# Dilated attention on TensorE: the products with the values of keys 16 apart, moved to two PSUM banks of their own

## The edit

The 16 value products of a head's distance-16 classes are no longer made twice (once a half, with 32 columns, added into bank `4 + f`), but once a head with 64 columns each (step `PC`, behind the values of `(f, b) == (0, 5)`), into banks 2 and 3. The scores and the sample's products take turns in banks 0 and 1. At the end of a half, a copy of the 32 x 16 columns of that half is made from banks 2 and 3 into a new SBUF tile `oS`, in the order of the queries, by ScalarE for half 0 and by VectorE for half 1; VectorE adds bank `4 + f` to it and multiplies the sum by `R_`. The load of the tenth output weight (`k == 9`), which lies on `oS`, waits for the last `oA`.

```diff
--- before.py
+++ after.py
@@ -105,6 +105,8 @@
         if n >= 4:
             h, f, b = pvs[n - 4]
             steps.append(("PV", h, f, b))
+            if (f, b) == (0, 5):
+                steps.append(("PC", h))
             if b == 5:
                 later.append((n + 1, ("norm", h, f)))
                 if f == 1 and h % 2 == 1 and h // 2 + 2 < 4:
@@ -528,6 +530,7 @@
     EX = [[at("EX%d%s" % (i, x), CV + 16960 + i * 2048 + j * 1024, [128, 512], BF16) for j, x in enumerate("AB")]
           for i in range(2)]
     qc = [at("qc%d" % i, TMP + 8192 if i == 0 else CV + 21056, [128, 1024], BF16) for i in range(2)]
+    oS = at("oS", CV + 23104, [128, 512], F32)
     ao_s = at("ao_s", TMP + 10240, [8, 512], BF16)
     oA = at("oA", XO, [128, 8, NT], BF16)
 
@@ -557,7 +560,7 @@
     S_BANK = {}
     for kind, *key in ATT:
         if kind in ("S", "sS", "sO", "sT"):
-            S_BANK[(kind, key[0])] = len(S_BANK) % 4
+            S_BANK[(kind, key[0])] = len(S_BANK) % 2
     BANDS = [tuple(s[2:]) for s in ATT if s[0] == "S" and len(s) == 5]
     E_OF = {item: EP[i % 6] for i, item in enumerate(BANDS)}
     E_OF.update({(h, x): EX[h % 2]["AB".index(x)] for h in range(8) for x in "AB"})
@@ -665,6 +668,8 @@
                 pool.wait_ge("att", "pv", 7, 1, 5)
                 pool.wait_ge("em", 7, 1, 4)
                 pool.wait_ge("qc", 7)
+            elif k == 9:
+                pool.wait_ge("oA", 7, 1)
             pool.h.dma_start(out=pc[WO_SLOT[k]], in_=woutP_d[k]).then_inc(*M.up16("pc%d" % WO_SLOT[k], "wo", k))
 
 
@@ -878,12 +883,6 @@
                         ex = EX[h % 2][j].rearrange("p (r x) -> p r x", r=8)
                         mm = pe.h.matmul(cls(banks[db])[:, 8 * j:8 * j + 8, :], val[:, 1, :], ex[:, :, 32 * f:32 * f + 32],
                                          start=False, stop=(j == 1))
-                    mm.then_inc(*M.up("att", "dn", h, f))
-                    pe.wait_ge("v16_%d" % (h // 2 % 2), h // 2)
-                    for r in range(16):
-                        x0 = r % 8 * 64 + 32 * f
-                        mm = pe.h.matmul(cls(banks[ob])[:, r, :], v16[h // 2 % 2][:, r, h % 2 * 128:(h % 2 + 1) * 128],
-                                         EX[h % 2][r // 8][:, x0:x0 + 32], start=False, stop=(r == 15))
                     held[ob] = ("oA", h, f)
                     held[db] = ("lnd", h, f)
                 else:
@@ -896,8 +895,20 @@
                     for rel, i0, i1 in SEGS[b]:
                         j = 8 + 4 * f + rel
                         mm = pe.h.matmul(banks[ob][:, i0 * 128:i1 * 128], VN[:, j, h * 128:(h + 1) * 128],
-                                         e[:, i0 * 128:i1 * 128], start=(b == 0), stop=False)
+                                         e[:, i0 * 128:i1 * 128], start=(b == 0), stop=(b == 4 and i1 == 4))
                 mm.then_inc(*M.up("att", "pv", h, f, b))
+            elif kind == "PC":
+                h = key[0]
+                take(2)
+                pe.wait_ge("em", h, "B")
+                pe.wait_ge("v16_%d" % (h // 2 % 2), h // 2)
+                for r in range(16):
+                    mm = pe.h.matmul(banks[2 + r // 8][:, r % 8 * 64:r % 8 * 64 + 64],
+                                     v16[h // 2 % 2][:, r, h % 2 * 128:(h % 2 + 1) * 128],
+                                     EX[h % 2][r // 8][:, r % 8 * 64:r % 8 * 64 + 64], start=True, stop=True)
+                mm.then_inc(*M.up("att", "pc", h))
+                held[2] = ("oA", h, 1)
+                held[3] = ("oA", h, 1)
             elif kind == "sS":
                 h = key[0]
                 bi = S_BANK[("sS", h)]
@@ -1064,9 +1075,13 @@
                     .then_inc(*M.up("ep", *item))
             elif kind == "norm":
                 h, f = key
-                act.wait_ge("att", "dn", h, f)
+                act.wait_ge("att", "pv", h, f, 5)
                 if (h, f) != (0, 0):
                     act.wait_ge("oA", h - (f == 0), 1 - f)
+                if f == 0:
+                    act.wait_ge("att", "pc", h)
+                    oc = psum[:, 2:4, :].rearrange("p b (r x) -> p x (b r)", r=8)[:, 0:32, :]
+                    act.h.copy(out=oS.rearrange("p (x r) -> p x r", r=16), in_=oc).then_inc(*M.up("oSa", h))
                 act.h.activation(out=R_, in_=banks[6 + f], func=AF.Ln).then_inc(*M.up("lnd", h, f))
                 act.wait_ge("lnd", h, f)
                 act.h.activation(out=R_, in_=R_, func=AF.Exp, scale=-1.0).then_inc(*M.up("rd", h, f))
@@ -1231,8 +1246,17 @@
             elif kind == "norm":
                 h, f = key
                 dve.wait_ge("att", "pv", h, f, 5)
+                dve.wait_ge("att", "pc", h)
+                if (h, f) != (0, 0):
+                    dve.wait_ge("oA", h - (f == 0), 1 - f)
+                if f:
+                    oc = psum[:, 2:4, :].rearrange("p b (r x) -> p x (b r)", r=8)[:, 32:64, :]
+                    dve.h.tensor_copy(out=oS.rearrange("p (x r) -> p x r", r=16), in_=oc).then_inc(*M.up("oSd", h))
+                dve.wait_ge("oSd" if f else "oSa", h)
+                dve.h.tensor_tensor(out=oS, in0=banks[4 + f], in1=oS, op=ALU.add).then_inc(*M.up("oS2", h, f))
+                dve.wait_ge("oS2", h, f)
                 dve.wait_ge("rd", h, f)
-                dve.h.tensor_tensor(out=oA[:, h, f * 512:(f + 1) * 512], in0=banks[4 + f], in1=R_, op=ALU.mult) \
+                dve.h.tensor_tensor(out=oA[:, h, f * 512:(f + 1) * 512], in0=oS, in1=R_, op=ALU.mult) \
                     .then_inc(*M.up("oA", h, f))
             elif kind == "sS":
                 h = key[0]
```

## The computation

```python
DILATED_PATTERNS = ((128, 1), (512, 4), (2048, 16))   # (window, dilation)

def dilated_band_attention(q, k, v, dil, band):
    # residues(t): positions split into dil classes by stride; with_prev: (previous, current) block of 128 keys
    ...
    s = jnp.einsum('brnqhd,brnkhd->brnhqk', qb, kk) * ATTN_SCALE
    ...
    mask = (delta >= 0) & (delta <= band) & (kpos >= 0)
    s = jnp.where(mask[:, None], s, -jnp.inf)
    lse = jax.nn.logsumexp(s, axis=-1)
    p = jnp.exp(s - lse[..., None])
    o = jnp.einsum('brnhqk,brnkhd->brnqhd', p, vv)
    ...
    return o, lse

def combine_patterns(outs, lses):
    w = jax.nn.softmax(jnp.stack(lses), axis=0)
    return jnp.einsum('pnth,pnthd->nthd', w, jnp.stack(outs))

def block_out(x, o_attn, c, w_out, ln1_g, ln1_b, w_up, w_down, ln2_g, ln2_b):
    n, t = x.shape[0], x.shape[1]
    mixed = jnp.concatenate([o_attn.astype(x.dtype).reshape(n, t, D_ATTN), c], axis=-1)
    z = jnp.einsum('nte,ed->ntd', mixed, w_out)
    h = layer_norm(DN_ALPHA * x + z, ln1_g, ln1_b)
    f = jnp.einsum('ntf,fd->ntd', jnp.square(jax.nn.relu(jnp.einsum('ntd,df->ntf', h, w_up))), w_down)
    return layer_norm(DN_ALPHA * h + f, ln2_g, ln2_b)
```

## Baseline

| what | value |
|---|---|
| median of 3 runs | 1529.47 us (1528.94 to 1530.73) |
| profiled execution, its own time | 1528.19 us |
| its span, on the slowest core (core 6) | 1527.0 us |
| spans of all cores | 1516.9 to 1527.0 us |
| PE, DVE, ACT, POOL busy over the span | 95%, 70%, 34%, 31% |
| attention stage on core 6 | about 434 to 537 us |
| 497 to 510 us: PE, DVE, ACT busy; granted clock | 12.42, 8.30, 9.73 us of 13; 1.00 |
| 510 to 523 us: PE, DVE, ACT busy; granted clock | 13.00, 8.26, 10.71 us of 13; 1.00 |
| 484 to 497 us: PE, DVE, ACT busy; granted clock | 10.19, 3.81, 5.27 us of 13; 0.74 |

### One profiled run, no edit

How to read it: one execution, slowest core, us unless ns; L and a number is a source line. 1 busy time by engine, 2 the same in 40 slices (tenths; PEclk the granted TensorE clock), 3 DMA queues, 4 the chain that set the end, 5 groups by cost and what they waited for, 6 DMA issues and landing times.

```text
span 1527.0 us, 32733 instructions; the slowest of 8 cores (1516.9 to 1527.0 us)
## 1 busy us (share of the span) xinstructions
PE 1456.7 (95%) x12036; PEld 1121.6 (73%) x12036; DVE 1062.4 (70%) x1486; ACT 517.8 (34%) x1060; POOL 468.6 (31%) x526
## 2 busy tenths in 40 slices
PE   4999999999998999899999998999999999999995
PEld 2666556888656666566888887888888888885675
DVE  0399999999855645864966756658567575683875
ACT  0211222342586822554033051150330512403665
POOL 5000000000021033433515515427255263452342
PEclk9999999999999999899999999999999999999998
DMA  9995894346599892565455557557565575594122
GB/s 140 157 159 89 146 169 101 91 113 119 89 138 156 158 193 69 118 100 80 74 81 86 84 93 118 86 85 148 89 121 98 97 132 91 111 161 75 65 82 79
DMA packets 93275, 169.50 MB, mean 111 GB/s; under 512 B 26256, under 2 KB 64560, under 8 KB 92608
## 3 DMA queue, kind: packets, MB, share of 16 engines
q0 software_dynamic: 52752, 114.41, 48.6%
q1 hardware_dynamic: 40368, 53.01, 13.7%
HBM read 259.46 MB, written 39.12 MB: 196 GB/s over the span
## 4 chain that ended last, share of the span: by engine, by line
PE 86%; DMA 5%; issue 3%; ACT 2%; DVE 2%; POOL 1%; DVEq 0%; ACTq 0%; POOLq 0%
PE ps L1499 41%; PE ps L746 24%; PE ps L1432 7%; PE ps L1415 5%; PE ps L1458 3%; DMA xo_s<-xo 3%; DMA vc<-cvP 2%; PE ps L777 1%; DVE acc L1658 1%; PE ps L852 1%; PE ps L898 1%; POOL xo_s L583 1%; PE ps L891 0%; ACT cB L1568 0%; PE ps L859 0%
## 5 line engine op out<-in xcount | busy, mean ns | idle before, releaser
L1707 DVE TENSOR_TENSOR acc<-ps,acc 128x516 f32<-128x516 f32 x328 | 225.8, 693 | 69.3 <-PE ps L1499 63.0
L1112 DVE SCALAR_TENSOR_TENSOR cacc<-u_ext,pch_s,cacc 128x1062 f32<-128x1062 bf16 x210 | 264.5, 1320 | 1.1
L746 PE MATMUL ps<-xo_s,slots 128*128 128x344 bf16 (+2 forms) x1248 | 186.0, 311 | 0.0
L746 PEld LDWEIGHTS ps<-xo_s,slots 128*128 128x128 bf16 x1248 | 122.0, 98 | 63.6 <-issue 0.4
L1586 ACT COPY sb<-ps 128x516 f32<-128x516 f32 x72 | 42.0, 584 | 367.6 <-PE ps L1499 367.6
L1351 POOL TENSOR_TENSOR ln_Q<-ln_Q,ln_g 128x344 f32<-128x344 f32 (+3 forms) x105 | 93.1, 886 | 152.1 <-ACT ln_g L1542 149.3
L591 POOL DMA_DIRECT2D slots<-winP x34 | 18.2, 576 | 358.7 <-PE ps L746 358.7
L1499 PE MATMUL ps<-hidden,pc 128*128 128x258 bf16 x896 | 118.8, 274 | 8.0 <-issue 3.9
L1499 PE MATMUL ps<-hidden,dsum 128*128 128x258 bf16 x896 | 117.6, 273 | 0.4 <-DVE acc L1701 0.4
L1499 PE MATMUL ps<-dT,pc 128*128 128x258 bf16 x896 | 117.2, 273 | 0.0
L1684 DVE TENSOR_TENSOR sb<-ps,sb 128x516 f32<-128x516 f32 x72 | 49.9, 693 | 96.2 <-PE ps L1499 96.2
(11 more groups left out here) (196 smaller groups left out, 2839.6 us busy)
## 6 DMA issues: line engine op xcount, KB each, us to landing
pc<-wupP POOLq DMA_DIRECT2D x64, 512.0 KB, 6.5
pc<-wdnP POOLq DMA_DIRECT2D x64, 512.0 KB, 7.0
slots<-winP POOLq DMA_DIRECT2D x34, 512.0 KB, 10.8
xr<-xTP SPq DMA_DIRECT2D x24, 344.0 KB, 4.3
pc<-woutP POOLq DMA_DIRECT2D x16, 512.0 KB, 14.3
ks<-ck SPq DMA_DIRECT2D x8, 1020.0 KB, 11.3
vs<-cv SPq DMA_DIRECT2D x8, 1020.0 KB, 16.5
koutT<-kst SPq DMA_DIRECT2D x24, 172.0 KB, 5.9
```

The lines of the kernel that those rows point to most:

```text
L746: mm = pe.h.matmul(out, l, r, start=(i == 0), stop=(i == n - 1))
L1112: dve.h.scalar_tensor_tensor(out=o, in0=i_, scalar=pch[:, ch, j:j + 1], in1=o, op0=ALU.mult, op1=ALU.add).then_inc(*M.up("tap", ch, j))
L1707: op = dve.h.tensor_tensor(out=a, in0=pp, in1=a, op=ALU.add)
```

## On the chip

The edit hardly moved the run time (+0.30%).

The changed kernel takes 1535.75 us (median of 11 runs, against 1530.26 us for 11 runs of the kernel before on the same chips). The ratio is 1.0030 with a 95% interval of 1.0019 to 1.0041, so the change makes the kernel slower by 2.9 to 6.3 us. (The medians come with a few disturbed runs among them; the ratio leaves those out.)

A forecast was written before the change was run, and what follows sets the result against it. TensorE was taken to set the pace where the change acts, except at one transfer. Losses of 1.3 + 4.9 less 1 us of clock gave 5.2 us slower: 1534.5 us, range 1528 to 1541, with 0.65 chance of slower.

The forecast's parts named there:

- The saving: Value products on TensorE: sixteen of 64 columns cost about what sixteen of 32 do, saving 0.47 us a head, 3.8 in all.
- The added passes: Per head, one more ScalarE pass of about 0.6 us and three more VectorE passes of about 0.69 us or less.
- New stalls of 1.7 us a head: TensorE in attention, with two banks between it and the other engines: 1.7 us of new stalls a head, overlaps allowed for.
- The wait for the sample's scaling: Scores at 479.77 us would wait for the sample's output scaling, ending 480.46: 0.7 us, more with VectorE's new work.
- The wait behind half 0's reciprocal: Scores begun at 479.11 us would wait for the exponential behind a reciprocal: 0.2 us, with the copy 0.8.
- the 0.2 us read from the old timeline: Wait of scores begun at 479.11 us for an exponential ending at 479.30, before the copy is counted: 0.2 us.
- A net loss of 1.2 us a head: Attention heads: 1.7 us of new stalls against 0.47 saved, 1.2 us net loss a head.
- The three pieces of the stage: Loss of 1.3 us before the transfer's issue, 3.6 absorbed under the transfer, 4.9 behind it less about 1 of clock.
- The wait for the transfer absorbs the loss of three heads: TensorE's 5.1 us stand before the sample's values would absorb the 3.6 us lost by three heads under the transfer.
- The clock, and the piece behind the stand: Four heads behind the transfer lose 4.9 us; a shorter stand gives back about 1 us of full clock.

## Afterwards

### Why the prediction came out right

The main cause of the outcome: score products had two PSUM banks in turn where they had four, while the engines that empty these banks got more to do before each release. TensorE waited 1.6 us before score products in the attention stage, and 15.2 us after the change. The saving of the change, 3.8 us of products, stayed real and was outweighed.

What each part costs is seen best in a stretch of 2.5 heads in which TensorE doesn't wait for the sample's values and its granted clock is 1.00: 29.82 us before, 33.38 after. With two banks alone it took 32.24 us (+1.0 us a head), with the added passes alone 30.60 (+0.3 a head), with the products halved alone 28.63 (-0.5 a head). That sums to +0.8 us a head; all together cost +1.4. So the two banks are the largest part: 1.0 us a head without the passes, and an estimated 1.6 with them (33.38 us less the 29.41 that the passes and the saved products add up to behind four banks). The passes cost 1.1 us a head behind two banks and 0.3 behind four. Over the whole stage (medians of the cores) the same runs gave +2.2, +0.6 and -2.5 us, and all together +6.3. All are smaller in size than eight times the price of a head, as a loss takes the place of, and a gain adds to, the time in which TensorE stands before the sample's values (3.9 us before the change, none after) and what it then works at the lower clock.

Point by point:

- **The saving.** Sixteen products of 64 columns were to cost what sixteen of 32 cost, 0.47 us. The chain of waits has 0.47 us for sixteen products of 64 columns (at 456.98 us, for one). With half of the products left out of the kernel before, it took 0.9973 of its time, about 4.1 us less; the 3.8 us foreseen lie inside the interval of 1.5 to 6.6 us.
- **The added passes.** 0.6 us for ScalarE's copy, 0.69 us or a little less for VectorE's: measured 0.58 us, and 0.68, 0.69 and 0.69 us.
- **New stalls of 1.7 us a head.** The wait before score products grew by 13.6 us in 8 heads: 1.7 us a head. The total was right, its parts less so, and their errors cancelled by luck. The wait for the sample's scaling was put at 0.7 us a head, and more with VectorE's new work. It was 4.4 / 8 = 0.55 us with that work and 1.7 / 8 = 0.2 us with two banks alone. In four heads of the changed kernel it was 0.65 to 0.82 us; in the other four it came 1.2 us behind another stall and was 0.35 us, so there the earlier stall had taken part of it. The wait behind half 0's reciprocal was put at 0.8 us. It was 0.80 us already with two banks and no copy, and 1.29 us with the copy where no other stall came shortly before it. So the 0.2 us read from the old timeline, to which the copy was added, was too low.
- **A net loss of 1.2 us a head.** From the sample's score products of the first head to those of the fourth it was 1.4 us a head. Between those of the sixth and the eighth head, 18 steps or 1.5 heads apart, the kernel before took 17.91 us on the cores where no wait for a transfer fell between them, and the changed one takes 19.87: 1.3 us a head.
- **The three pieces of the stage.** Predicted were +1.3 us before the sample's scores of the first head, 0 under the transfer of the sample's values, and +4.9 with 1 us of clock back behind it, so +3.9. Medians of the cores: 13.5 to 14.8 (+1.3), 39.9 to 41.5 (+1.6), 49.8 to 52.6 us (+2.8). The middle missed by 1.6 us upward and the end by 1.1 downward, so it is partly luck that the sum of 5.2 us came out inside the measured 2.9 to 6.3. (Added to 1529.47 us it gives 1534.7; 1534.5 was put down.)
- **The wait for the transfer absorbs the loss of three heads.** Before the change TensorE stood for 5.1 us before the sample's values on the slowest core, and this was to hide 3.6 us. The step was read from one core and holds only for it and one other. On the two cores with the longest stand (5.1 and 5.5 us) the piece under the transfer went from 41.8 and 42.2 to 41.5 us. On the core with the shortest (1.8 us) it went from 36.5 to 41.5. All eight cores now take 41.5 us, so the transfer no longer sets that piece. The metric is the slowest core, and in the profiled execution the slowest core (1527.0 us) had one of the two long stands, which is why the step served. The core with the longest stand was the fifth slowest (1520.5 us), so this too is partly luck.
- **The clock, and the piece behind the stand.** Before the change, on the slowest core, TensorE stood for 5.1 us until 486.8 us. The granted clock fell to 0.50, the lower of its two levels, at 486.5 us and was 1.00 again at 493.3, with TensorE busy all the time from 486.8 on: from 486.8 to 496 us its mean was 0.65, up to 3.2 us lost. The other cores lost 1.7 to 2.9 us in this piece, and the median of all is 2.2. In the changed kernel seven cores have 1.00 there throughout. (In the first piece seven cores of the changed kernel have 3.4 us at 0.50, against two before; the core without it was no faster, 15.0 us against 13.8 to 14.9.) So the clock gave back about 2 us (3.2 on the slowest core) and not 1. The piece grew by 2.8 us all the same, so the loss in it before the clock's part is 5.0 us by the medians, as forecast (4.9), and 2.7 + 3.2 = 5.9 us from slowest core to slowest core. The clock's term was the one set too low.

Not all of the loss shows as a wait. On core 0, whose mean clock from the first score product to the end of the stage was 0.98 in both kernels, TensorE's idle time grew by 9.2 us and its busy time fell by 1.0, where 3.8 us of products had gone. I read the 2.8 us between as overlap lost: a score matmul alone has a row of 0.38 us, while back to back such matmuls start 0.22 us apart, and each stall leaves one standing alone. In the stretch of 2.5 heads named above the same shows: TensorE's busy time grew by 0.9 us with two banks alone, and by 0.8 us, the saved products taken off, both in the changed kernel and in the one without the added passes. So this part of the loss comes with the two banks and does not depend on how long the stalls are. That it is lost overlap was worked out from the rows and not tested by a run.

### What to carry to other kernels

Banks taken away from a rotation and work put on the engines that empty it cost more together than the two apart: here 1.0 us and 0.3 us a head alone, and 1.9 us for both (1.4 with 0.5 us of products saved). Where TensorE has a long wait for a transfer in the stage, that wait can take up the loss and make the first look nearly free, so take the price of a change from a stretch without such a wait. Before trading PSUM banks for fewer products, find the longest run of work that the emptying engine does without freeing a bank (here copy, ln and exp, 1.8 us) and see whether the banks left cover it. And read such a wait on every core before counting on it to absorb a loss: here it ranged from 1.8 to 5.5 us.

### What the runs showed of the hardware

A product of 64 columns cost no more here than one of 32: sixteen products of 32 columns took 0.47 us in the kernel before, sixteen of 64 columns take 0.47 us in the changed one, 29.4 ns each. Their rows are alike too; the kernel before, then the kernel after, each over the attention stage (busy, mean ns):

```profile
L885 PE MATMUL ps<-EX0B,v 128*128 128x32 bf16 x64 | 3.2, 193 | 0.0
```

```profile
L906 PE MATMUL ps<-EX0B,v 128*128 128x64 bf16 x32 | 1.6, 193 | 0.0
```

What differs beside the width is where they write. The 32-column products wrote every sixteenth column of a bank, the 64-column products write one run. Other pieces of the chain of waits of the kernel after (start us, length us) show what each kind of write costs:

```profile
448.92 0.40 PE ps L919 x16
...
455.89 0.22 PE ps L893 x2
456.11 0.22 PE ps L897 x2
456.33 0.22 PE ps L857 x2
456.55 0.43 PE ps L884 x2
456.98 0.47 PE ps L906 x16
```

Two products that together write 512 columns in a run take 0.22 us (L893, L897, L857), 0.42 ns a column. The two of the denominator (L884), which also write 512 columns together, but each every sixteenth column, take 0.43 us, 0.84 ns a column. At 0.84 ns, 32 columns take 26.9 ns, at 0.42 ns 64 columns take 26.9 ns as well. So the likely reason for the equal price is the spread write, at half the speed; that it is the write and not the read of `EX` in pieces was not tested apart.

The sample's score products, 8 columns each, take 0.40 us for sixteen (L919), 25 ns each. The Trainium skill, "TensorE: Matmul & The Clock Gate", Part 1, says that start-to-start never drops below about 25 ns however few the columns are, and this trace agrees.
